# A decoder layer in f32: the first two modulation chunks split by channel block, and one mean subtraction moved from VectorE to GpSimd

## The edit

Three edits go together. Chunks 0 and 1 are loaded so that each holds the shift and the scale of one channel block, by two transfers of 128 columns each; they are copied, turned, added and applied singly, and the contraction step of block 0 stands between the two. Later `first_mm` steps move up in TensorE's order, some `keep_warm` matmuls are gone, and the load of the first projection weights is issued ahead of chunk 1. After the layer norm, the mean of blocks 2 and 3 is subtracted by GpSimd ahead of its sample work, and that of blocks 4 and 5 after it.

```diff
+N_SINGLE = 2
@@ def load_start(q):
+            if q < N_SINGLE:
+                both_cols = dst.rearrange("p k n -> p (k n)").rearrange("p (k s n) -> p k s n", k=KT, s=2)
+                for a in range(2):
+                    cols = w_ada_v[:, :, D * a + 128 * q:D * a + 128 * q + 128]
+                    sp.dma_start(both_cols[:, :, a, :], cols).then_inc(start_in[ADA_BUF[q]], 16)
+                return
...
+        load_first(0)
         load_start(1)
-        load_first(0)
         load_start(2)
@@ def ada_first(pe, q):
+        if q == 1:
+            pe.wait_ge(ada_mod, 1)
...
+    def ada_turn_single(pe, q):
+
+        pe.wait_ge(ada_row, q + 1)
+        for hh in range(2 * q, 2 * q + 2):
+            mm = nc.tensor.transpose(psum[:, ADA_BANK[0], 128 * hh:128 * hh + 128], rowbuf[:, 0, 128 * hh:128 * hh + 128], ident)
+        mm.then_inc(ada_turned, 1)
@@ TensorE
         ada_first(pe, 0)
         keep_warm(2)
         pe.wait_ge(rows_ready, 1)
+        ada_turn_single(pe, 0)
         turn_x()
         keep_warm(2)
+        first_mm(pe, 0, 0, 3)
         ada_first(pe, 1)
-        keep_warm(1)
-        ada_turn(pe, 0)
+        first_mm(pe, 0, 3, FIRST_N)
+        ada_turn_single(pe, 1)
         ada_first(pe, 2)
-        keep_warm(1)
-        first_mm(pe, 0)
+        first_mm(pe, 1, 0, 3)
         ada_first(pe, 3)
-        first_mm(pe, 1, 0, 3)
+        first_mm(pe, 1, 3, FIRST_N)
         ada_turn(pe, 1)
-        first_mm(pe, 1, 3, FIRST_N)
         ada_first(pe, 4)
+        first_mm(pe, 2)
         ada_first(pe, 5)
...
@@ ScalarE
+        def ada_rows_single(q):
+            act.wait_ge(ada_used, q + 1)
+            nc.scalar.activation(rowbuf[:, 0, 256 * q:256 * q + 256], psum[:, ADA_BANK[0], 256 * q:256 * q + 256],
+                                 ACT.Copy).then_inc(ada_row, 1)
+        ada_rows_single(0)
...
@@ VectorE, opening
+        def ada_add_single(q):
...
+        def modulate_single(k):
+            dve.wait_ge(ada_mod, k + 1)
+            modulate_samples(qkvg, xT, k, 0, 1, 1)
+            modulate_prompt(qkvg, xT, k, 0, 1, h_ready)
+        ada_add_single(0)
...
+        modulate_single(0)
+        lo_static(dve, 0)
+        rest_of(qkvg, 0, h_hi, h_lo)
+        lo_static(dve, 1)
+        ada_add_single(1)
+        modulate_single(1)
+        rest_of(qkvg, 1, h_hi, h_lo)
@@ VectorE, after the layer norm
         h2_rest(1)
-        centre_pair(2)
-        dve.wait_ge(dve_link.sem, dve_link.n)
+        dve.wait_ge(centred, 1)
         h2_scaled(2)
         h2_scaled(3)
...
             if m in (4, 6):
-                dve.wait_ge(centred, m // 2 - 1)
+                dve.wait_ge(centred, m // 2)
@@ GpSimd
-        centre(4)
+        centre(2)
         pool.wait_ge(centred_s, 1)
         pool.wait_ge(rstd_ready, 1)
         h2_sample(0, 2)
         h2_sample(2, KT)
+        centre(4)
         centre(6)
```

More of the change, by code:

```diff
@@ L758, in unit_mm, with start_need @@
         mm.then_inc(half_used, 1)
+    def start_need(q):
+        return 16 * sum(2 if p < N_SINGLE else 1 for p in range(q + 1) if ADA_BUF[p] == ADA_BUF[q])
     def ada_mm(pe, q, src, arrived, need):
@@ L764, in ada_mm @@
         if a == 0 and i >= 2:
-            pe.wait_ge(ada_mod, i - 1)
+            pe.wait_ge(ada_mod, i)
         for kk in range(4):
@@ L773, in ada_first @@
         i, a, src = q // 2, q % 2, ada_s[ADA_BUF[q]][:].rearrange("p k n -> p (k n)")
-        pe.wait_ge(start_in[ADA_BUF[q]], 16 * ADA_BUF[:q + 1].count(ADA_BUF[q]))
+        pe.wait_ge(start_in[ADA_BUF[q]], start_need(q))
         if a == 0 and i >= 2:
-            pe.wait_ge(ada_mod, i - 1)
+            pe.wait_ge(ada_mod, i)
+        if q == 1:
+            pe.wait_ge(ada_mod, 1)
         for kk in range(KT):
@@ L782, in ada_start @@
     def ada_start(pe, q):
-        ada_mm(pe, q, ada_s[ADA_BUF[q]], start_in[ADA_BUF[q]], 16 * ADA_BUF[:q + 1].count(ADA_BUF[q]))
+        ada_mm(pe, q, ada_s[ADA_BUF[q]], start_in[ADA_BUF[q]], start_need(q))
     def ada_ring(pe, n):
@@ L788, in ada_turn @@
     def ada_turn(pe, i):
-        pe.wait_ge(ada_row, i + 1)
+        pe.wait_ge(ada_row, i + 2)
         for hh in range(4):
             mm = nc.tensor.transpose(psum[:, ADA_BANK[i], 128 * hh:128 * hh + 128], rowbuf[:, i % 2, 128 * hh:128 * hh + 128], ident)
+        mm.then_inc(ada_turned, 1)
[3 more added lines that the diff above has]
+            mm = nc.tensor.transpose(psum[:, ADA_BANK[0], 128 * hh:128 * hh + 128], rowbuf[:, 0, 128 * hh:128 * hh + 128], ident)
         mm.then_inc(ada_turned, 1)
@@ L844, in _ @@
         pe.wait_ge(rows_ready, 1)
+        ada_turn_single(pe, 0)
         turn_x()
         keep_warm(2)
+        first_mm(pe, 0, 0, 3)
         ada_first(pe, 1)
-        keep_warm(1)
-        ada_turn(pe, 0)
+        first_mm(pe, 0, 3, FIRST_N)
+        ada_turn_single(pe, 1)
         ada_first(pe, 2)
-        keep_warm(1)
-        first_mm(pe, 0)
+        first_mm(pe, 1, 0, 3)
         ada_first(pe, 3)
-        first_mm(pe, 1, 0, 3)
+        first_mm(pe, 1, 3, FIRST_N)
         ada_turn(pe, 1)
-        first_mm(pe, 1, 3, FIRST_N)
         ada_first(pe, 4)
+        first_mm(pe, 2)
         ada_first(pe, 5)
-        first_mm(pe, 2, 0, 3)
+        first_mm(pe, 3, 0, 3)
         ada_turn(pe, 2)
-        first_mm(pe, 2, 3, FIRST_N)
+        first_mm(pe, 3, 3, FIRST_N)
         ada_first(pe, 6)
-        first_mm(pe, 3)
+        first_mm(pe, 4)
         ada_first(pe, 7)
-        first_mm(pe, 4, 0, 3)
+        first_mm(pe, 5, 0, 3)
         ada_turn(pe, 3)
-        first_mm(pe, 4, 3, FIRST_N)
-        for k in range(5, KT):
+        first_mm(pe, 5, 3, FIRST_N)
+        for k in range(6, KT):
             first_mm(pe, k)
@@ L904, in _ @@
                 nc.tensor.transpose(psum[0:SAMPLE, bank, 256:384], qkvg[:, blk, PROMPT:TOK], ident).then_inc(tok_turned, 1)
-        pe.wait_ge(ada_mod, 10)
+        pe.wait_ge(ada_mod, 11)
         def keys_turn(i):
@@ L1253, in _ @@
                 if hcol == 1 and kk == 0:
-                    pe.wait_ge(ada_mod, 12)
+                    pe.wait_ge(ada_mod, 13)
                 for m in range(4):
@@ L1299, in _ @@
                                  ACT.Copy).then_inc(x_ready_act, 1)
-        for p in range(4):
+        hi_static(act, 0)
+        h_leading(0)
+        hi_static(act, 1)
+        ada_rows_single(1)
+        h_leading(1)
+        for p in range(1, 4):
             if p != 1:
@@ L1543, in ada_add @@
             j = i
-            dve.wait_ge(ada_turned, i + 1)
+            dve.wait_ge(ada_turned, i + 2)
             by_group = psum[:, ADA_BANK[i], :].rearrange("p (h k c) -> p h c k", h=4, k=4)[:, :, 0:9, :]
@@ L1555, in ada_add, with modulate_samples @@
                             lnp[:, 4 * j:4 * j + 4].unsqueeze(2).broadcast_to([128, 4, 9]), ALU.add).then_inc(ada_mod, 1)
[L1557 to L1561, removed]
+        def ada_add_single(q):
+            dve.wait_ge(ada_turned, q + 1)
+            by_group = psum[:, ADA_BANK[0], 256 * q:256 * q + 256].rearrange("p (s k c) -> p s c k", s=2, k=4)[:, :, 0:9, :]
+            summed = mod_t[:, 2 * q:2 * q + 2, :]
+            link(V.tensor_reduce(summed, by_group, mybir.AxisListType.X, ALU.add))
+            V.tensor_tensor(mod[:, 0:16, :].rearrange("p (s m) c -> p s m c", s=2)[:, :, q, :], summed,
+                            lnp[:, 0:16].rearrange("p (s m) -> p s m", s=2)[:, :, q:q + 1].broadcast_to([128, 2, 9]),
+                            ALU.add).then_inc(ada_mod, 1)
+        def modulate_samples(dst, src, k, sh, sc, n=2):
+            by_b = lambda i: mod[:, 8 * i + k:8 * i + k + n, 1:9].unsqueeze(3).broadcast_to([128, n, DEC_B, DEC_T])
+            d4 = dst[:, k:k + n, PROMPT:TOK].rearrange("p k (b t) -> p k b t", t=DEC_T)
+            s4 = src[:, k:k + n, PROMPT:TOK].rearrange("p k (b t) -> p k b t", t=DEC_T)
             link(V.tensor_tensor(d4, s4, by_b(sc), ALU.mult))
@@ L1573, in modulate_pair @@
         def modulate_pair(p):
-            dve.wait_ge(ada_mod, p + 1)
+            dve.wait_ge(ada_mod, p + 2)
             modulate_samples(qkvg, xT, 2 * p, 0, 1)
@@ L1594, in _ @@
             modulate_pair(p)
-            if p == 0:
-                lo_static(dve, 0)
             rest_of(qkvg, 2 * p, h_hi, h_lo)
-            if p == 0:
-                lo_static(dve, 1)
             rest_of(qkvg, 2 * p + 1, h_hi, h_lo)
@@ L1676, in _ @@
             if i == 9:
-                dve.wait_ge(ada_mod, 10)
+                dve.wait_ge(ada_mod, 11)
                 gain, bias = (lnp[:, c:c + 8].unsqueeze(2).broadcast_to([128, 8, 9]) for c in (48, 56))
@@ L1906, in second @@
                 residual(4 * hcol + m, 4 * hcol + m, 5, z2_ready)
-        dve.wait_ge(ada_mod, 12)
+        dve.wait_ge(ada_mod, 13)
         for nb in range(H_DOWN, H_DOWN + 11):
@@ L2037, in _ @@
         h2_sample(2, KT)
+        centre(4)
         centre(6)
-        pool.wait_ge(centred, 2)
+        pool.wait_ge(centred, 3)
         pool.wait_ge(h2_lo, KT + 2)
```

## The program it belongs to

```python
mod = (silu(c) @ w_ada + b_ada).reshape(B, 6, 1, 1024)      # 9 rows of c: 1 prompt, 8 samples
sh1, sc1, g1, sh2, sc2, g2 = [mod[:, i] for i in range(6)]
h = x * (1 + sc1) + sh1
qa, ka, va, qb, kb, vb, ga, gb = split(h @ w_in)
...                                                          # two attention branches, projections
x = layer_norm(ALPHA * x + g1 * (merged @ w_o), ln1_g, ln1_b)
h2 = x * (1 + sc2) + sh2
up, gt = split(h2 @ w_up)
x = layer_norm(ALPHA * x + g2 * ((silu(gt) * up) @ w_down), ln2_g, ln2_b)
```

## Baseline

| | before |
|---|---|
| time, median of 3 runs | 531.41 us |
| profiled execution's own time | 529.26 us |
| its span | 527.6 us |
| TensorE busy | 504.2 us (96%) |
| VectorE busy | 293.8 us (56%) |
| ScalarE busy | 223.6 us (42%) |
| GpSimd busy | 94.0 us (18%) |
| mean granted TensorE clock | 0.993 of full |

### Its profile

The page is one execution under the profiler, slowest core; times in us unless marked ns, Lnnn a source line. Parts: engine busy times, 40 slices in busy tenths (PEclk is TensorE's granted clock), DMA queues, the critical chain, the costliest instruction groups (busy, mean ns, idle before and its releaser), DMA issues.

```text
span 527.6 us, 10081 instructions
## 1 busy us (share of the span) xinstructions
PE 504.2 (96%) x3932; PEld 460.5 (87%) x3932; DVE 293.8 (56%) x564; ACT 223.6 (42%) x370; POOL 94.0 (18%) x137
## 2 busy tenths in 40 slices
PE   5899899999999999998899799999999999999997
PEld 3678788888778998888898499998999999999996
DVE  0555776758435543556775866543644454466344
ACT  1434433325436453547336454563444443333312
POOL 2000211127800000001450509631011100000000
PEclk9999999999999999999899999999999999999999
DMA  8999996595996820832745716599777745364102
GB/s 264 393 393 391 381 393 247 170 376 194 329 304 195 266 81 32 271 115 69 255 145 160 238 43 201 163 373 312 283 259 257 259 175 171 106 222 160 41 0 91
DMA packets 85437, 115.80 MB, mean 219 GB/s; under 512 B 3785, under 2 KB 67465, under 8 KB 84884
## 3 DMA queue, kind: packets, MB, share of 16 engines
q1 hardware_dynamic: 83572, 102.76, 57.6%
q0 software_dynamic: 1824, 12.47, 6.5%
HBM read 111.94 MB, written 13.57 MB: 238 GB/s over the span
## 4 chain that ended last, share of the span: by engine, by line
PE 72%; DMA 10%; SPq 6%; ACT 4%; DVE 3%; issue 2%; POOL 1%; ACTq 0%; DVEq 0%; POOLq 0%
PE psum L746 20%; PE psum L748 19%; PE psum L747 19%; DMA raw<-in_w_in 4%; DMA raw<-in_w_up 3%; PE psum L919 2%; SPq L581 2%; SPq L563 2%; PE psum L1039 2%; DMA ada_s<-in_w_ada 2%; ACT w_hi L494 2%; PE psum L992 1%; PE psum L767 1%; PE psum L1025 1%; PE psum L983 1%
## 5 line engine op out<-in xcount | busy, mean ns | idle before, releaser
L499 DVE TENSOR_TENSOR w_lo<-raw,w_hi 128x1024 fp32r<-128x1024 f32 (+1 forms) x120 | 146.5, 1224 | 152.1 <-ACT w_hi L494 151.9
L746 PE MATMUL psum<-act_hi,w_hi 128*128 128x288 f32 x736 | 223.2, 303 | 7.3 <-DVE act_lo L1842 3.3
L747 PE MATMUL psum<-act_lo,w_hi 128*128 128x288 f32 x736 | 218.5, 297 | 0.0
L748 PE MATMUL psum<-act_hi,w_lo 128*128 128x288 f32 x736 | 217.8, 296 | 0.0
L494 ACT ACTIVATE w_hi<-raw 128x1024 fp32r<-128x1024 f32 (+1 forms) x120 | 124.1, 1040 | 106.4 <-PE psum L748 84.5
L746 PEld LDWEIGHTS psum<-act_hi,w_hi 128*128 128x128 f32 x736 | 139.3, 189 | 20.7 <-issue 13.0
L748 PEld LDWEIGHTS psum<-act_hi,w_lo 128*128 128x128 f32 x736 | 139.9, 190 | 0.0
L747 PEld LDWEIGHTS psum<-act_lo,w_hi 128*128 128x128 f32 x736 | 139.7, 190 | 0.1
L746 PE MATMUL psum<-f_hi,w_hi 128*128 128x288 f32 x176 | 52.4, 298 | 0.6 <-DVE f_t L1880 0.6
L747 PE MATMUL psum<-f_lo,w_hi 128*128 128x288 f32 x176 | 51.9, 295 | 0.0
L748 PE MATMUL psum<-f_hi,w_lo 128*128 128x288 f32 x176 | 51.8, 294 | 0.0
(11 more groups left out here) (213 smaller groups left out, 582.3 us busy)
## 6 DMA issues: line engine op xcount, KB each, us to landing
ada_s<-in_w_ada SPq DMA_DIRECT2D x22, 1024.0 KB, 10.0
raw<-in_w_up SPq DMA_DIRECT2D x22, 1024.0 KB, 5.6
raw<-in_w_in SPq DMA_DIRECT2D x17, 1024.0 KB, 10.0
raw<-in_w_down SPq DMA_DIRECT2D x10, 1024.0 KB, 5.0
out<-in_cache_kv_a POOLq DMA_DIRECT2D x16, 504.0 KB, 6.8
raw<-in_w_o SPq DMA_DIRECT2D x4, 1024.0 KB, 6.2
raw<-in_w_in SPq DMA_DIRECT2D x4, 768.0 KB, 11.1
kvin<-in_cache_kv_a SPq DMA_DIRECT2D x8, 256.0 KB, 3.8
```

The lines of the kernel that those rows point to most:

```text
L499: nc.vector.tensor_tensor(part(w_lo, slot4, by_rows), raw_half(rslot, hh, by_rows), part(w_hi, slot4, by_rows).bitcast(F32), ALU.subtract) ...
L746: nc.tensor.matmul(out, hi_l, hi_r, start=start, stop=False, skip_group_check=True)
L747: nc.tensor.matmul(out, hi_l, lo_r, start=False, stop=False, skip_group_check=True)
L748: return nc.tensor.matmul(out, lo_l, hi_r, start=False, stop=stop, skip_group_check=True)
```

## A guess before measuring

The prediction took transfers to bound the opening and VectorE's order to be on the path after the layer norm. It summed 531.41 + 0.3 - 1.0 - 0.5 = 530.2 us, range 528.0 to 532.6 us.

## Timing with the edit

The kernel now needs 1.2% more time.

The changed kernel is slower: 537.09 us against 531.14 us (medians of 4 runs each), a ratio of 1.0121 with a 95% interval of 1.0082 to 1.016. Run again beside the kernel before, it took 535.77 us (11 runs) against 530.87 us (22 runs), ratio 1.009, interval 1.0054 to 1.0126. Medians are over all executions; the ratios, and the means further down, leave out three slow executions: one of these 11, one of the 10 with fillers, and one of the first 31 of the kernel before.

A forecast was written before the change was run, and what follows sets the result against it.

The forecast's parts named there:

- the transfers set the pace, so count 0 for the opening: Opening: transfers at 390 GB/s bound it, TensorE would wait for the load ending near 53 us; gain 0.
- the first step would come two or three microseconds earlier: Opening: handling block 0 alone may bring the first contraction step forward by two or three microseconds.
- counted the granted clock only for the stage after the layer norm: After the layer norm: a shorter wait may spare slow matmuls at a lower clock, at most 1.5 us, counted 0.5 us.
- The half-length transfers: Opening: 2 MB now come in pieces of half the row length, a loss of about 0.3 us.
- TensorE goes on about 1.0 us earlier: After the layer norm: without VectorE's 1.02 us subtraction, TensorE's wait for block 2 ends about 1.0 us earlier.
- the two terms that the prediction gave for it: After the layer norm: 1.0 us from TensorE going on earlier, plus 0.5 us from fewer matmuls at a lower clock.
- a part of the 1.02 us subtraction being given back: After the layer norm: two GpSimd subtractions, 298.2 to 301.7 us, would give back part of VectorE's 1.02 us.
- strongest way to the slower side: GpSimd subtractions hold VectorE's products until 301.7 us, half-length transfers cost 1.5 us: near 533.2 us; chance of slower 0.14.

The follow-up runs named there:

- with fillers: Six more filler matmuls ahead of the first contraction step, against the changed kernel; 533.76 us (10 runs), ratio 1.0057 to the kernel before.

## Afterwards

### Why the prediction was wrong

**The cause of the outcome.** The changed kernel is slower because its new order of TensorE puts each contraction step right behind the turn of its own pair of channel blocks, and puts the second chunk of the next pair behind that step. This closes a loop: turn, modulation, step, chunk, next turn. TensorE waited 8.7 us for modulated blocks in the opening (0.8 us before). It came to the turn of the fifth pair, ahead of which both orders have the same work, at 60.20 instead of 54.24 us. With the old order of steps put back and all else of the change kept, the kernel took 531.8 us, ratio 1.0009 (0.9973 to 1.0045) to the kernel before. With that order alone put into the kernel before, it took 535.1 us, ratio 1.006 (1.0018 to 1.0102). With chunks 3, 5 and 7 taken ahead of the steps that they had stood behind, the changed kernel fell from 535.8 to 532.4 us.

**The step that failed: "the transfers set the pace, so count 0 for the opening".** The prediction read 390 GB/s and ScalarE's 4.18 us of idle time ahead of the second projection chunk, took its landing near 53 us as fixed, and concluded that nothing that TensorE does earlier or later in the opening would count. In the kernel before, TensorE's slack against that landing was one wait of 1.53 us: ScalarE, late by the landing, copied out the rows of the fifth pair only then. The new order made TensorE 6.0 us late at that place, four times the slack. Nor is a landing fixed: the SyncE queue issues loads in order, and one of them waits until TensorE has used the last of the first eight chunks. The three loads with that one took the queue 7.0 us before and 12.2 us after (view of SyncE's timeline):

```profile
33.44 12.18 SPq L588 DMA_DIRECT2D ada_s<-in_w_ada  x3
45.66 8.21 SPq L564 DMA_DIRECT2D raw<-in_w_in  x3
```

The transfers from 45 to 50 us fell from 400 to 341 GB/s. A full queue says something of the order of work that fills it, and nothing of another order.

**What it left out: the latency from a turn to its step.** The prediction assumed that the first step would come two or three microseconds earlier; it came 4.9 us earlier (17.18 instead of 22.06 us). It never asked what the later steps, moved up behind it, would wait for. The sum could be made from the kernel before. After the third pair's turn at 31.90 us VectorE first splits two weight halves (1.83 us), then adds, modulates and subtracts, until 36.94 us for both blocks:

```profile
32.35 1.83 DVE L499 TENSOR_TENSOR w_lo<-raw,w_hi 128x768 fp32r<-128x768 f32 x2 [1.97 <-ACT w_hi L494]
34.10 0.30 DVE L1547 TENSOR_REDUCE mod_t<-psum 128x36 f32<-128x144 f32 x1
34.43 0.20 DVE L1549 TENSOR_TENSOR mod<-mod_t,lnp 128x36 f32<-128x36 f32 x1
...
36.11 0.83 DVE L1571 TENSOR_TENSOR act_lo<-qkvg,act_hi 128x288 fp32r<-128x288 f32 x2 [0.19 <-ACT act_hi L1294]
```

The first of the two blocks is ready near 36.5 us, 4.6 us after the turn. From the start of this turn to its step the new order has only the turn itself, half a step (1.2 us) and one chunk (1.07 us), together about 2.8 us, so a wait of some 1.8 us had to follow by this estimate; 1.76 us was measured there, at 41.58 us, and 1.66 and 1.88 us at the pairs beside it. The old order had a whole step (2.4 us) and another chunk in between, and no wait.

**The clock in the opening.** The prediction counted the granted clock only for the stage after the layer norm. Over 14 executions the changed kernel lost 7.0 ± 0.5 us to the low clock, the kernel before 5.0 ± 0.3 us over 52. The difference of 2.0 us comes on top of 2.9 us in span times clock (527.2 against 524.3 us). That the new waits bring these stretches is not shown. Behind the first wait (1.89 us, until 17.18 us) the clock fell in both traces of the changed kernel, but not in the two with the same wait and the later steps put back or the odd chunks taken ahead. Behind the next three it never fell. Behind the last, near 50 us, it fell to between 0.50 and 0.58 from 51 to 54 us in three of the four traces with the new order of steps, and in none of the four others. With fillers in place of the first wait and the other four waits left, the low-clock loss was 4.4 ± 0.7 us, that of the kernel before, and span times clock stayed at 527.4 us.

**The half-length transfers.** For 2 MB in pieces of half the row length the prediction counted 0.3 us. With the later steps put back the pieces are still there, and the ratio to the kernel before is 1.0009 (0.9973 to 1.0045): a cost of 0.3 us can't be seen in this, a large one is excluded.

**The second step that failed: "TensorE goes on about 1.0 us earlier" after the layer norm.** The wait for block 2 fell from 1.79 to 0.58 us, and the stage became 1.45 us shorter, nearly the sum of the two terms that the prediction gave for it (1.0 us of wait, 0.5 us of clock). That is luck, since block 2 of `h2` did not start earlier. Measured from ScalarE's writing of `off_mean`, with which the stage begins, it started 0.1 us later each time that GpSimd did the subtraction:

| kernel | mean of blocks 2 and 3 | wait for block 2 | block 2 after `off_mean` | low clock | `off_mean` to first scaled block |
|---|---|---|---|---|---|
| before | VectorE | 1.79 us | 10.55 us | behind block 2's start | 25.0 us |
| before, steps moved ahead | VectorE | 0.60 us | 10.53 us | ahead of it | 23.5 us |
| before, mean moved | GpSimd | 0.66 us | 10.64 us | ahead of it | 23.6 us |
| changed | GpSimd | 0.58 us | 10.65 us | ahead of it | 23.6 us |
| changed, odd chunks ahead | GpSimd | 1.88 us | 10.63 us | behind it | 25.1 us |

The second and the last row part the edit from the clock. These are their lines for `off_mean` and for the start of block 2:

```profile
295.50 0.41 ACT L1453 ACTIVATE off_mean<-psum 128x288 f32<-128x288 f32 x1
306.03 0.41 PE L746 MATMUL psum<-act_hi,w_hi 128*128 128x288 f32 x1 [0.60 <-DVE act_lo L1843]
```

```profile
294.49 0.40 ACT L1483 ACTIVATE off_mean<-psum 128x288 f32<-128x288 f32 x1
305.12 0.55 PE L753 MATMUL psum<-act_hi,w_hi 128*128 128x288 f32 x1 [1.88 <-DVE act_lo L1892]
```

Every one of these traces has one low-clock stretch in this stage, with matmuls 0.24 instead of 0.13 us apart. Where it lies ahead of block 2, the slow matmuls of blocks 0 and 1 fill time in which TensorE would have waited; where it lies behind, they cost about 1.5 us. The place of the stretch goes with those 1.5 us, whichever engine subtracts the mean. The three further traces with the mean on GpSimd (the changed kernel again, with fillers, with the steps back) have it ahead and give 10.63 to 10.64 us and 23.6 us. Why it lies ahead in one trace and behind in another stays open; with two traces that have the mean on VectorE, one of each kind, an influence of the edit can't be excluded.

The prediction had counted on a part of the 1.02 us subtraction being given back; all of it was. With two GpSimd subtractions side by side (2.89 us), VectorE's pair of products took 2.18 us instead of 1.79, and the subtraction behind it 1.50 us instead of 0.48 us. The Trainium skill, "GPSIMD Engine Reference", Key points, says that GpSimd shares its SBUF interfaces with VectorE and that the two contend where a VectorE instruction has two SBUF inputs. These products read `xT` and `rstd`, and the trace agrees. In the whole kernel the edit alone gave a ratio of 1.0002 (0.9967 to 1.0037), which fits no gain and can't exclude 1.5 us. The prediction's strongest way to the slower side named this stage and the transfers; the loss came from neither.

### What to carry to other kernels

When work is moved ahead on one engine, sum the latency from what releases it to what it needs, from the trace of the kernel before, and set beside it the durations of what the new order leaves in between; the difference is a wait each time round. Look above all at what stands behind the moved work in the same queue: if the next round's release is there, the wait repeats and adds up. A stage paced by transfers forgives delay only up to the slack that its waits show, and a load whose issue waits for a compute engine isn't on a fixed schedule. A wait that shrinks is a gain only if what stands behind it starts earlier, measured from an event ahead of both; slower work ahead of a wait shrinks it too.

### What the runs showed of the hardware

Executions of the kernel before differ by several microseconds, from 527.07 to 534.28 us in 30 runs, and much of this is the granted clock. Its means gather near 0.997, 0.994, 0.990, 0.987 and 0.983; a step of 0.003 of the span is about 1.7 us, which by estimate is one low-clock stretch more or less. Span times clock varied less (standard deviation 1.2 us, against 2.0 us for the span).

Waits of 1.5 to 2.0 us on TensorE were sometimes followed by such a stretch: the wait of 1.99 us until 257.20 us before, and that of 1.89 us until 17.18 us after, but not those of 1.66, 1.76 and 1.88 us until 32.19, 41.58 and 50.11 us in the same trace. After the first wait of 1.89 us it came in two of four traces.

VectorE's instructions of 128x256 with two inputs in SBUF ran slower beside a GpSimd subtraction of 128x512: 1.50 us beside it, 0.48 us without it (VectorE, `act_lo` from `h_t` and `act_hi`, in the changed kernel and in the kernel before).
